# Two weight slots of the first expert loaded ahead into free arena pieces

**Trace summary.** One profiled execution on the slowest core, in us unless ns is written; L12 is line 12 of the kernel. 1 busy time (PEld: TensorE's weight loads), 2 busy tenths in 40 slices (PEclk: granted clock), 3 DMA queues, 4 the chain that ended last, 5 costly groups with the idle time before them and its releaser, 6 DMA issues.

```text
span 2893.6 us, 35403 instructions
## 1 busy us (share of the span) xinstructions
PE 2220.4 (77%) x15652; PEld 1296.3 (45%) x15652; DVE 647.5 (22%) x1143; ACT 332.0 (11%) x604; POOL 118.0 (4%) x103
## 2 busy tenths in 40 slices
PE   5999786655566666678888755788886999867998
PEld 2444463222222322234444322635774884645873
DVE  1111552101011111122222100644442000631000
ACT  2001321000010000011011000312112000221000
POOL 0001100000000000001111000000220000100000
PEclk8999887999999999999999999878998999888999
DMA  8445612899999999999999999435301463302450
GB/s 338 179 151 193 229 55 78 353 422 425 424 424 422 421 418 421 424 408 424 425 424 424 424 425 412 139 130 176 117 1 58 149 215 110 117 31 87 146 210 22
DMA packets 158889, 755.93 MB, mean 261 GB/s; under 512 B 12233, under 2 KB 75721, under 8 KB 102033
## 3 DMA queue, kind: packets, MB, share of 16 engines
q1 hardware_dynamic: 158736, 753.67, 65.7%
HBM read 752.58 MB, written 1.05 MB: 260 GB/s over the span
## 4 chain that ended last, share of the span: by engine, by line
PE 51%; DMA 38%; DVE 6%; ACT 3%; issue 2%; POOL 0%; DVEq 0%; SPq 0%; ACTq 0%; POOLq 0%
DMA ring<-w_up_dram 13%; DMA ring<-w_gate_dram 12%; PE psum L530 11%; PE psum L473 10%; DMA ring<-w_down_dram 9%; PE psum L557 5%; DMA ring<-hyb_w_dram 3%; PE psum L1025 3%; PE psum L414 2%; PE psum L1414 2%; PE psum L393 2%; PE psum L1133 2%; PE psum L1089 1%; PE psum L1480 1%; PE psum L864 1%
## 5 line engine op out<-in xcount | busy, mean ns | idle before, releaser
L1025 PE MATMUL psum<-ring,arena 128*32 128x320 f32 x4096 | 359.1, 467 | 283.0 <-DMA ring<-w_up_dram 142.9
L530 PE MATMUL psum<-arena,ring 128*128 128x256 f32 x1408 | 307.7, 382 | 5.6 <-issue 5.6
L1025 PEld LDWEIGHTS psum<-ring,arena 128*32 128x32 f32 x4096 | 112.2, 111 | 441.2 <-DMA ring<-w_up_dram 174.8
L1089 PE MATMUL psum<-ring,arena 128*32 128x512 f32 x1344 | 211.7, 603 | 108.3 <-DMA ring<-w_down_dram 108.3
L530 PEld LDWEIGHTS psum<-arena,ring 128*128 128x128 f32 x1408 | 269.7, 192 | 43.4 <-issue 6.2
L473 PE MATMUL psum<-ring,arena 128*128 128x512 f32 x608 | 275.5, 615 | 13.1 <-ACT arena L2500 5.0
L473 PEld LDWEIGHTS psum<-ring,arena 128*128 128x128 f32 x608 | 119.4, 198 | 166.0 <-issue 166.0
L393 PE MATMUL psum<-consts,arena 128*128 128x128 f32 x550 | 101.2, 332 | 120.1 <-DVE arena L1564 71.5
L1089 PEld LDWEIGHTS psum<-ring,arena 128*32 128x32 f32 x1344 | 47.5, 109 | 248.1 <-DMA ring<-w_down_dram 173.2
L393 PEld LDWEIGHTS psum<-consts,arena 128*128 128x128 f32 x550 | 81.0, 180 | 173.1 <-DVE arena L1564 70.6
L557 PE MATMUL psum<-ring,arena 128*128 128x512 f32 x352 | 151.4, 592 | 0.0
(11 more groups left out here) (357 smaller groups left out, 2103.5 us busy)
## 6 DMA issues: line engine op xcount, KB each, us to landing
ring<-w_gate_dram SPq DMA_DIRECT2D x128, 1376.0 KB, 18.2
ring<-w_up_dram SPq DMA_DIRECT2D x128, 1376.0 KB, 18.2
ring<-w_down_dram SPq DMA_DIRECT2D x112, 1536.0 KB, 20.0
ring<-w_mod_dram SPq DMA_DIRECT2D x72, 1024.0 KB, 5.0
ring<-w_ffn_in_dram SPq DMA_DIRECT2D x88, 512.0 KB, 5.1
ring<-w_ffn_out_dram SPq DMA_DIRECT2D x14, 1536.0 KB, 6.7
ring<-w_in_dram SPq DMA_DIRECT2D x16, 1024.0 KB, 5.3
ring<-hyb_w_dram SPq DMA_DIRECT2D x10, 1024.0 KB, 16.8
```

What stands on the lines that cost most here:

```text
L530: ins = nc.tensor.matmul(b[:, i * 256:(i + 1) * 256], ws[k // 4][:, k % 4, u, i * P:(i + 1) * P], R(XT + k * 256, 256), start=(k == 0), st ...
L1025: ins = nc.tensor.matmul(banks[u][c][32 * j:32 * j + 32, 0:GMAIN], R(XST + k * HALF + e * CAP, CAP), w3[:, 64 * c:64 * c + 64, QGROUP * j: ...
L1089: ins = nc.tensor.matmul(ybanks[half][32 * c:32 * c + 32, :], stationary, w, start=((half, c) not in begun), stop=(unit >= 36), skip_group ...
```

**Old kernel.**

| what | value |
|---|---|
| median of 3 runs | 2893.08 us (2890.18 to 2895.75) |
| the profiled execution's own time | 2895.4 us |
| its span in the trace | 2893.6 us |
| PE busy | 2220.4 us, 77% of the span |
| DVE, ACT, POOL busy | 647.5, 332.0, 118.0 us |
| moved by DMA | 755.93 MB, mean 261 GB/s over the span |
| chain of waits, by engine | PE 51%, DMA 38%, DVE 6%, ACT 3%, issue 2% |
| mean granted TensorE clock | 0.941 of full speed |

**Task.**

```python
def ec_moe(h, w_router, w_gate, w_up, w_down):
    bsz, n_tok, d = h.shape
    cap = EC_CAPACITY_FACTOR * n_tok // N_EXPERTS          # 32 rows for each expert
    aff = jax.nn.softmax(jnp.einsum('btd,de->bte', h, w_router).astype(jnp.float32), axis=-1)
    gate, idx = lax.top_k(jnp.swapaxes(aff, 1, 2), cap)
    xs = jax.vmap(lambda hb, ib: hb[ib])(h, idx)
    hid = (jax.nn.silu(jnp.einsum('becd,edf->becf', xs, w_gate))
           * jnp.einsum('becd,edf->becf', xs, w_up))
    y = jnp.einsum('becf,efd->becd', hid, w_down) * gate[..., None].astype(h.dtype)
    return jax.vmap(lambda yb, ib: jnp.zeros((n_tok, d), y.dtype).at[ib.reshape(-1)].add(yb.reshape(-1, d)))(y, idx)

# first_block
        mix = jnp.concatenate([na_o, hg_o], axis=-1) @ w_out[l]
        x = x + gt1 * rms_norm(mix, g_post1[l])
        h2 = modulate(rms_norm(x, g_pre2[l]), sh2, sc2)
        x = x + gt2 * rms_norm(ec_moe(h2, w_router[l], w_gate[l], w_up[l], w_down[l]), g_post2[l])
```

**Change tried.** The two loads of the first expert's row block k = 3 (gate and up) leave the ring. SyncE issues them ahead of all other loads of that expert, into arena columns 9216 to 11968 and 13312 to 16064, once the mixer's second result tile is ready (mix_ready, line 1834). TensorE waits for a semaphore of their own at k = 3 and reads them there; nothing is freed by these products. All later entries of the ring stand two places further forward. No product is added or removed.

```diff
@@ -136,6 +136,7 @@
         A = sb("arena", 23552)
         psum = ctx.enter_context(nc.psum_tensor("psum", [P, 8, HALF], F32))
 
+        early_loaded = semaphore("early_loaded")
         bank_filled = [semaphore(f"bank{b}_filled") for b in range(8)]
         bank_drained = [semaphore(f"bank{b}_drained") for b in range(8)]
         slot_loaded = [semaphore(f"slot{s}_loaded") for s in range(RING)]
@@ -337,6 +338,12 @@
 
         DELTA_PASSES = [(0, 0), (0, 1)]
 
+
+        EARLY = 3
+
+        def early(u):
+            return R((9216, 13312)[u], SLOT)
+
         def sm(at, n):
             return small[:, at:at + n]
 
@@ -1014,9 +1021,14 @@
                     if e % 2 == 0 and k == (4 if e == 0 else 0):
                         scatter_rows(e)
                     for u in range(2):
-                        enlist(("expert", e, u, k))
-                        pe.wait_ge(slot_loaded[slot_of(("expert", e, u, k))], count_of[("expert", e, u, k)])
-                        w = slot(slot_of(("expert", e, u, k)))
+                        if (e, k) == (0, EARLY):
+                            if u == 0:
+                                pe.wait_ge(early_loaded, 16 * tally.due(early_loaded, 2))
+                            w = early(u)
+                        else:
+                            enlist(("expert", e, u, k))
+                            pe.wait_ge(slot_loaded[slot_of(("expert", e, u, k))], count_of[("expert", e, u, k)])
+                            w = slot(slot_of(("expert", e, u, k)))
 
 
                         w3 = w[:, 0:QROWS * P].rearrange("p (r q) -> p r q", q=QROWS)
@@ -1036,9 +1048,9 @@
                                                    stop=(k == 7), skip_group_check=True)
                             if j == 3 and k == 7:
                                 ins.then_inc(bank_filled[bank_of(("gu", e, u, 1))], 1)
-                            elif j == 3:
+                            elif j == 3 and (e, k) != (0, EARLY):
                                 ins.then_inc(weights_used, 1)
-                            if j == 3:
+                            if j == 3 and (e, k) != (0, EARLY):
                                 frees(("expert", e, u, k), ("gu", e, u, 1) if k == 7 else None)
                         next(beside, None)
                 for _step in beside:
@@ -3114,10 +3126,16 @@
             for c in range(2):
                 proj_in("out1", T["w_out"], c * 512, 512, c)
             for e in range(N_EXPERTS):
-                if e == 1:
+                if e == 0:
+                    s.wait_ge(mix_ready, tally.due(mix_ready, 2))
+                    for u, name in enumerate(("w_gate", "w_up")):
+                        load(early(u)[:, 0:D_EXPERT], T[name][0, EARLY * P:(EARLY + 1) * P, :], early_loaded)
+                elif e == 1:
                     biases(T["b_mod_2"][0], XT)
                 for k in range(KT):
                     for u, name in enumerate(("w_gate", "w_up")):
+                        if (e, k) == (0, EARLY):
+                            continue
                         weights_in(("expert", e, u, k), (T[name][e, k * P:(k + 1) * P, :], lambda s: s[:, 0:D_EXPERT]))
                         if k == u == 0 and 5 <= e <= 8:
                             at = 512 + 256 * (e - 5)
```

**Estimate beforehand.** The prediction took the experts to be bound by their weight stream; moving two loads of 3.30 us each into the idle stretch gave 2893.1 - 6.6 = 2886.5 us, with added work free, range 2883.5 to 2890.0 us.

**Effect.** New time over old: 0.9961, so close to no change.

| | before | changed |
|---|---|---|
| median | 2893.27 us (2890.18 to 2895.75, 5 runs) | 2881.21 us (2880.89 to 2886.59, 5 runs) |
| ratio | | 0.9961, 95% interval 0.9946 to 0.9975 |
| profiled execution, its span | 2895.4 us, 2893.6 us | 2880.89 us, 2879.1 us |
| PE busy | 2220.4 us | 2212.8 us |

What follows compares the result with a forecast made beforehand.

Steps and rivals of the forecast that it cites:

- The price used: In the full weight stream, each load costs 3.30 us, so two loads moved out save 6.6 us.
- the added work costs nothing: Before the experts: early loads start about 429.6 us, all eight are in long before 515 us; TensorE never waits.
- The first refill: At the ring's restart, TensorE finishes the two arena pieces and meets the first refilled slot as it lands, without waiting.
- The step that failed: Outside the stream: its start stays at 516.97 us, and everything behind the experts moves 6.6 us earlier.
- The fear named beside the forecast: Later stages, moved against the clock throttle, lose more than the stream gains: some 2900 us; slower had chance 0.04.
- the shift: Stages behind the experts start 6.6 us earlier, which might move them against TensorE's clock throttle.
- the milder fear: Where the stream waits for TensorE anyway, part of the gain vanishes: 2889 us, no change; within 0.2% had chance 0.32.

Runs made afterwards that it cites:

- the repeat: The changed kernel run again unedited, beside the kernel before: 2887.68 us (2880.77 to 2889.58, 12 runs), ratio 0.9981.
- ring loads first: Changed kernel with the two k = 0 ring loads issued ahead of the early pair again: 2887.81 us (10 runs), ratio 0.9981 against the kernel before.

**Why the forecast missed, step by step.**

The forecast was 2886.5 us, 6.6 us under the kernel before, with a range of 2883.5 to 2890.0; the measured median was 2881.21 us against 2893.27 us, ratio 0.9961 (0.9946 to 0.9975), so the time fell on the forecast side but below the range. Three parts of the span are told apart here: the weight stream, from the first load behind the idle gap to the landing of the last expert's last load; the head in front of it; and the tail behind it.

**The cause of the gain is two slots less in a full weight stream, and it is worth 6.4 us.** In it the DMA engines run at 422 GB/s before and 421 GB/s after, with a busy share of 1.01. It took 1285.70 us before and 1279.26 us after. With the early loads issued but the same slots still carried by the ring, it took 1285.69 us and the kernel 2895.58 us, ratio 1.0007 (0.9999 to 1.0016). With one slot taken out it took 1281.96 us; with two, three traces gave 1279.05, 1279.26 and 1279.35 us. The price used, one issue interval of 3.30 us for a slot, was right for the pair: 3.2 to 3.3 us a slot. A single slot gave 3.7 us, and the second then 2.6 to 2.9 us; why the steps are uneven is open. The Trainium skill, "DMA: Bandwidth & Descriptors", section Measured, gives 425 GB/s for 16 MB loaded by a core alone with loads issued from GpSimd; here, with loads issued from SyncE, the trace shows 421 to 422 GB/s over the stream and 426 GB/s in a stretch of 20 us within it.

**That the added work costs nothing was right.** The early loads went out at 428.79 us (429.6 was said), the last of the eight loads was issued at 459.52 us and the experts' products began at 511.46 us, and TensorE took up the arena pieces and the first refilled slot without a wait. The first refill was said to land just as it is needed; its load had gone out at 513.15 us and it was read at 524.20 us, so there was more room than that. Where the ring's two loads of the first row block stand makes no difference that the runs can show: with them put back ahead of the early pair the kernel took 2887.81 us, and the unedited changed kernel beside it 2887.68 us.

**The step that failed is the one that held everything outside the stream fixed.** The sum let all behind the stream move along by 6.6 us and all ahead of it stand still. It had no term for when TensorE's clock changes there, and the range left only 3.0 us below the forecast. In the first trace of the changed kernel head and tail were 3.82 and 4.24 us shorter than before, together more than the stream gave. They are not the change's doing as far as the runs show: the same program, traced again, had a head of 517.66 us and a tail of 1090.79 us, as before (516.97 and 1090.93). What differs is when the clock changes around stretches in which TensorE has run little.

The 64 matmuls of the first mixer's output projection took 27.72 us where the granted clock had risen to 2.4 GHz before they began, and 29.12 us before the change (29.13 us in the repeat), where it stayed at 1.2 GHz for their first 2.8 us or so; the 64 of the second mixer took 27.72 us, and 30.08 us before (30.07 us in the repeat). Those two account for 1.4 us of the head and 2.35 us of the tail. The router's products give another 1.15 us (6.75 against 5.60 us): the clock fell to 1.2 GHz about 0.3 us into them before and about 1.5 us there. The gathering's give 0.5 us (16.24 against 15.74 us): the clock rose 4.5 us into them before and 3.5 us there. The 0.8 us ahead of the first projection are in part something else: the first weight load took 7.57 instead of 7.93 us. Some 1.4 us of the tail ahead of the second projection and 0.5 us behind it were not followed to a cause. The Trainium skill, "TensorE: Matmul & The Clock Gate", section What's actually happening, says that the number of matmuls at the slow clock varies from run to run of the same kernel; the two traces of the changed kernel agree, with 29.13 and 27.72 us for the 64 matmuls of the first projection.

**So the first measurement was partly luck.** Over 12 more runs the changed kernel took 2887.68 us (2880.77 to 2889.58) against 2892.82 us for the one before (2886.24 to 2896.79), ratio 0.9981 (0.9971 to 0.9991). By the means these are 2886.6 and 2892.6 us, 6.0 us apart, where the stream gives 6.4. With the first five of each, all 17 runs of the changed kernel have a mean of 2885.3 us and all 40 of the one before 2892.7 us, 7.4 us apart. Four of the first five lay between 2880.89 and 2881.26 us, two of the other twelve below 2883 us.

**The fear named beside the forecast**, that later stages lose by the shift against the clock, looked at the right thing, the clock outside the stream, but the first result moved the other way, and no run showed the loss it gave (some 2900 us). The clock changes at other moments from run to run of one and the same program, so the shift is not needed for it. A gain lost where the stream waits for TensorE was the milder fear; hardly any was lost, as the stream kept 6.4 of 6.6 us.

Open: whether the shift makes an early rise of the clock somewhat likelier, or whether the first five runs fell as they did by chance. Only one of the first five was traced. A kernel that keeps TensorE busy through the gaps was not tried; it would show how much of the scatter goes away.

**What to carry to other kernels.**

When a long stretch is bound by its weight stream and an idle gap of the DMA engines lies ahead of it, each slot loaded in the gap is worth about one issue interval of the stream, here 3.3 us, if there is free memory outside the ring that holds it until it is used. Split the span at the stream's first issue and its last landing: that gave the same stream to 0.3 us in three traces, where the times of single runs scatter over 10 us. Where stages of matmuls follow idle time, give the range a term for when the clock rises, at least the spread of the runs of before, and don't credit a gain in those stages to the change until a repeat of the same program shows it again.

**What the runs showed of the hardware.**

- The changed kernel gave spans of 2879.1 and 2887.5 us with the weight stream equal to 0.2 us; PE busy was 2212.8 and 2222.9 us for the same 15652 records of PE.
- The 64 matmuls (128x512, fp32) of the first mixer's projection took 27.72 or 29.11 to 29.14 us, those of the second mixer's 27.72, 29.43 or 30.07 to 30.09 us, by how long they ran at 1.2 GHz before the clock rose. In the first projection the late rise came with DMA share 1.00 (the changed kernel's repeat, 29.13 us) as with 0.00 (the kernel before, 29.12 us), so loads running beside do not decide it.
- The 32 matmuls of the gathering, all begun at 1.2 GHz, saw the clock rise 2.9, 3.5, 4.5 and 4.6 us after their start (ring loads first, first trace of the changed kernel, before, repeat).
- The stream of some 540 MB (421 GB/s over 1279 us) is steady from run to run: with two slots taken out three traces lie within 0.3 us.
